# Prompt scores of a sparse-attention decoder step: three fp32r passes over rounded parts, two heads at a time, in place of plain fp32

## The chip, the core and the metric

The kernel runs on one core of a Trainium2 chip. A core has TensorE (matrix products, the profile's PE; its weight loads are PEld), VectorE (DVE), ScalarE (ACT), GpSimd (POOL) and SyncE (SP, which starts transfers). Each engine works through its own list in order and meets the others at semaphores. SBUF is the on-chip memory of 128 partitions; PSUM holds what TensorE writes, here in eight banks of 128 x 512 fp32. The metric is the device time of one execution in microseconds (us).

## What is computed

One layer of a decoder over 512 prompt tokens and 8 x 4 sample tokens: a norm, one input projection, sparse attention in three branches, a gated mixer beside it, output projections and a final norm. The change touches the selected and the window branch of the prompt. Cut to those (8 heads of 64, in 2 groups with a key each; with 512 prompt tokens both branches are plain causal attention):

```python
q5 = q.reshape(B, Tq, KV_HEADS, HPG, dh) * (dh ** -0.5)
s = jnp.einsum('bqgjd,bqgnkd->bgjqnk', q5, kg)     # selected keys
p = masked_softmax(s, msel)
o_sel = jnp.einsum('bgjqm,bgqmd->bqgjd', p, vg)
s = jnp.einsum('bqgjd,bkgd->bgjqk', q5, kw)        # window keys
p = masked_softmax(s, mw)
o_win = jnp.einsum('bgjqk,bkgd->bqgjd', p, vw)
```

Everything is given and returned in fp32.

## The kernel before

TensorE's main work is the projections: tiles of 128 x 272 or 128 x 256 (line 1629). Their operands have been split into a rounded part (hi, in the type fp32r) and the rest (lo), and each product is three fp32r passes, hi x hi, hi x lo, lo x hi. ScalarE makes the hi parts of weights (line 951), VectorE the lo parts (line 1214).

The order of all engines' work comes from one list, ORDER, made by `plan()`. Every engine walks the list and takes from each step what is its own, so a step's place in the list is its place in each engine's queue. `main(n)` puts the next n projection groups there, with the hi and lo steps of the weights that come later.

The steps around the change, in the order of the list:

- `kt` and `qkS` (the sample tokens' keys, two rounds q of three chunks c): four transposes each (line 1838), put into SBUF in turn by ScalarE (line 1084) and VectorE (line 1401), then the scores of the chunk (line 1852). There are two PSUM banks t0 and t1 for transposed data, used in turn, so a third `kt` waits until the first has been copied out.
- `s_pv`, `s_out`: the sample tokens' product with the values; `s_out` copies it (line 1471), turns it (line 1902) and multiplies it into za in eight small operations on VectorE (line 1478).
- `cs`, `cx`, `cn`: the compressed branch of one tile of 128 prompt tokens: scores (line 1909) and their maximum, the exponential on ScalarE (line 1108), the norm (lines 1497 to 1504).
- The prompt's units u = 0 to 15: four to each tile i of 128 queries, each with 4 heads of one branch, against (i + 1) x 128 keys. `ps` makes the scores of two heads, one of each group, in two calls a unit (line 1936): fp32 products over 64 rows, rows 0 to 63 for group 0 and 64 to 127 for group 1, each into its own of three PSUM banks. VectorE adds the mask and takes the maximum (line 1524), ScalarE takes the exponentials (`px`, line 1122), VectorE divides by the sums (`pn`, lines 1535, 1538, 1540), TensorE turns the result (`pt`, line 1943), VectorE or ScalarE copies it out (lines 1511 and 1115), and TensorE multiplies it with the values (`pp`, line 1950).

Between these, main groups fill TensorE's list. A call of `ps` is allowed to write a bank when the mask step three scores earlier is done (`p_masked`). In the listing, `S` are the three score banks, `TB` is t0 and t1, `qT` and `kT` are the turned queries and keys.

Of the kernel before, what the change touches and what calls it, by code (L numbers as in the profile page):

```python
# [14 lines left out]
F32 = mybir.dt.float32  # L15
F32R = mybir.dt.float32r
I32 = mybir.dt.int32
U32 = mybir.dt.uint32
ALU = mybir.AluOpType
# [3 lines left out]
P = 128  # L23
D = 1024
KD = D // P
TP, NB, TQ = 512, 8, 4
TS = NB * TQ
T = TP + TS
NT = TP // P
HALF = T // 2  # L30
G, J, H, DH = 2, 4, 8, 64
# [102 lines left out]
PARAMS = {}  # L134
# [17 lines left out]
NCH = 10  # L152
# [19 lines left out]
def plan():  # L172
    order, groups = [], []
    for s, (name, kind, _, _) in enumerate(SLOTS):
        if kind in ("tm", "wo"):
            tiles = [("main", s, i, 0) for i in range(NT)]
            if s == 0:
                a, b = tiles, [("main", 1, i, 0) for i in range(NT)]
# [83 lines left out]
    for c in range(1, NCH):  # L262
# [11 lines left out]
        s, after = take()  # L274
# [5 lines left out]
    for q in range(NQ):  # L280
        for c in range(3):
            order += [("kt", q, c, b) for b in range(QB)]
            main(AFTER_KEYS[c])
            order += [("qkS", q, c)]
        for n, step in enumerate(("s_max", "s_turn", "s_imp", "s_mask", "s_exp", "s_scale")):
            if (q, step) == (NQ - 1, "s_scale"):
                order += [("cs", 0)]
            order += [(step, q)]
            main(AFTER_STEP[q][n])
        order += [("s_pv", q), ("s_out", q)]  # L290
# [13 lines left out]
            pending.append(("pp", u, kt))  # L304
            products(2)

    order += [("cx", 0)]
    for u, (i, g, y) in enumerate(units):
        n = u % 4
        order += [("ps", u, 0)]  # L310
        if u:
            order += [("pn", u - 1)]
            main(min(1, limit - state["n"]))
            order += [("ps", u, 1)]
            main(min(AFTER_SCORES[u] - 1, limit - state["n"]))
        else:
            main(AFTER_FIRST_SCORES)
            order += [("cn", 0), ("ps", 0, 1)]
            main(min(AFTER_SCORES[u], limit - state["n"]))
        if n == 1:  # L320
            order += [("cv", i, 0), ("cv", i, 1)]
        if u:
            turn_unit(u - 1)
        if n == 0:
            order += [("ct", i, 0), ("ct", i, 1)]
        order += [("px", u)]
        if n == 0:
            products(0)
            order += [("oz", i - 1)] if i else []
        if i < NT - 1 and n:  # L330
            order += [(("cs", "cx", "cn")[n - 1], i + 1)]
    order += [("pn", len(units) - 1)]
    main(min(BEFORE_LAST_PRODUCTS, limit - state["n"]))
    turn_unit(len(units) - 1)
# [9 lines left out]
    while state["n"] < len(groups):  # L344
        s = groups[state["n"]]
# [54 lines left out]
T_USE, T_AT = [], {}  # L400
# [69 lines left out]
def nsa_gmlp_layer(nc, x_p, x_s, ck_cmp, cv_cmp, ck_sel, cv_sel, ck_win, cv_win, pages, w_in, w1k, w1v, w_sp,  # L470
# [4 lines left out]
    with ctx:  # L475
        def sb(name, shape, dt=F32):
            return ctx.enter_context(nc.sbuf_tensor(name, shape, dt))

        def sem(name):
            return ctx.enter_context(nc.semaphore(name))  # L480
# [6 lines left out]
        sg = sb("sg", [P, 4, T])  # L487
        za = sb("za", [P, 4, T])
        cst = sb("cst", [P, NC_CONST])
        prm = sb("prm", [P, N_PARAM])  # L490
        wsT = sb("wsT", [P, 4, P])
        w_bd = sb("w_bd", [TS, 4, TS])
        kcT = sb("kcT", [P, NB, NCS])
# [21 lines left out]
        def placed(name, col, shape, dt=F32):  # L515
            return nc.alloc_sbuf_tensor_at(name, shape, dt, offset=at0 + 4 * col)

        qT = placed("qT", 0, [P, J, TP])
        kT = placed("kT", 2048, [P, 2, TP])
        v_tok = placed("v_tok", 4096, [P, 2, NT + 1, P])  # L520
        U = placed("U", 5376, [P, 13832])
        x_hi, x_lo = placed("x_hi", 0, [P, 8, T], F32R), placed("x_lo", 4352, [P, 8, T], F32R)
# [46 lines left out]
        def sig_at(b, d):  # L569
# [44 lines left out]
        p_scored, p_bias, p_masked, p_exp, p_scaled = (sem("p_scored"), sem("p_bias"), sem("p_masked"), sem("p_exp"),  # L614
                                                       sem("p_scaled"))
        mix_ready = sem("mix_ready")
        m_sum, m_hi, m_lo = sem("m_sum"), sem("m_hi"), sem("m_lo")
        f_ssq, f_ms, f_root, f_out = sem("f_ssq"), sem("f_ms"), sem("f_root"), sem("f_out")
        f_inv, f_part, f_sum, f_out_act = sem("f_inv"), sem("f_part"), sem("f_sum"), sem("f_out_act")
# [19 lines left out]
        def wait_evacuated(eng, t):  # L639

            e = T_USE[t]
            eng.wait_ge(t_act if e == "act" else t_dve, count(T_USE, t + 1, e))
# [25 lines left out]
        def tok(i):  # L668
            return slice(i * P, (i + 1) * P) if i < NT else slice(TP, T)
# [253 lines left out]
        def _(act):  # L923
            for s in ORDER:
                kind = s[0]
# [113 lines left out]
                elif kind == "qT":  # L1039
                    i = s[1]  # L1040
                    act.wait_ge(t_done, t + 1)
                    nc.scalar.copy(qT[:, :, tok(i)], TB[t % 2][:, :].rearrange("p (j n) -> p j n", j=J)).then_inc(t_act, 1)
                elif kind == "lnr":
                    act.wait_ge(var_ready, NT + 1)
                    nc.scalar.activation(st[:, 25:30], st[:, 20:25], ACT.Sqrt).then_inc(std_ready, 1)
# [105 lines left out]
        def _(dve):  # L1151
# [24 lines left out]
            for s in ORDER:  # L1176
# [88 lines left out]
                elif kind == "ln":  # L1265
# [5 lines left out]
                    seq(v.bn_aggr(st[0:r, 106:108], st[0:r, 100:106]))  # L1271
                    seq(v.tensor_copy(st[0:r, 15 + i:16 + i], st[0:r, 106:107]))
                    v.tensor_scalar(st[0:r, 20 + i:21 + i], st[0:r, 107:108], EPS, None, ALU.add).then_inc(var_ready, 1)
                elif kind == "ln2":
                    i = s[1]
                    if i == 0:
# [343 lines left out]
        def _(pe):  # L1620
# [11 lines left out]
            for s in ORDER:  # L1632
# [292 lines left out]
                elif kind == "ps":  # L1925
# [3 lines left out]
                    for g in range(G):  # L1929
                        k = J * u + 2 * jj + g  # L1930
                        if k >= 3:
                            pe.wait_ge(p_masked, k - 2)
                        if k == 0:
                            pe.wait_ge(s_exp, NQ)
                        r = slice(64 * g, 64 * g + 64)
                        mm(S[k % 3][:, 0:n], qT[r, 2 * jh + jj, tok(i)], kT[r, y, 0:n], start=True, stop=True).then_inc(p_scored, 1)  # L1936
                elif kind == "pt":
                    u, kt = s[1], s[2]
                    if kt == 0:
# [73 lines left out]
```

## Time and profile before

| | |
|---|---|
| median of 3 runs | 622.74 us (622.61 to 623.9) |
| the profiled execution's own time | 622.7 us |
| its span, first to last instruction | 621.0 us |
| PE busy | 585.7 us, 94% of the span |
| DVE busy | 344.1 us, 55% |
| ACT busy | 248.2 us, 40% |
| granted TensorE clock, mean | 0.983 of 2.4 GHz |

The rows further down come from one profiled execution. "Busy" of PE is a union of modelled matmul times, which overlap in the pipeline; the pace of matmuls is better read from the distance of their starts. In the rows an fp32 product shows as two MATMUL records and an fp32r product as one. Names read out<-moving,stationary; `U` is a large shared region that holds probabilities, copies and loads by turns.

### The profile page before, as it was taken

The numbers are of one execution on the slowest core, as the hardware profiler recorded it, in microseconds if no ns is written. First come the engines' busy times: TensorE is split into PE (matmuls) and PEld (weight loads), VectorE is DVE, ScalarE is ACT, GpSimd is POOL, SyncE is SP. The second block draws the span as 40 slices with busy tenths as digits, with TensorE's granted clock in tenths as the row PEclk, the third lists the DMA queues.
The fourth block names the chain that finished last, engine by engine and source line by source line (L and its number), as shares of the span: only waits on it lengthen the run. The fifth ranks groups of instructions, "written<-read, shape, count | busy, mean of one in ns | idle before, by whom it ended". The sixth has DMA issues, their size and how long they took to land.

```text
span 621.0 us, 12850 instructions
## 1 busy us (share of the span) xinstructions
PE 585.7 (94%) x5262; PEld 519.9 (84%) x5262; DVE 344.1 (55%) x846; ACT 248.2 (40%) x557; POOL 77.1 (12%) x129
## 2 busy tenths in 40 slices
PE   7899999999899999988999999999999999997993
PEld 5899999999788997977888887666577899997992
DVE  5632213787687653353373756767655457762265
ACT  5543345447133434332331544435453352231333
POOL 0025431121011124504200000000000000000000
PEclk9999999999889999989999999999999999998998
DMA  9347723351353244924521220201111423306103
GB/s 309 136 139 231 237 69 135 137 193 62 103 170 135 72 136 137 334 73 148 225 84 55 68 69 2 69 1 35 35 34 35 143 70 103 102 2 237 35 2 144
DMA packets 45709, 70.02 MB, mean 113 GB/s; under 512 B 4178, under 2 KB 36114, under 8 KB 45395
## 3 DMA queue, kind: packets, MB, share of 16 engines
q1 hardware_dynamic: 38016, 44.85, 22.7%
q0 software_dynamic: 6912, 23.24, 11.0%
q10 hardware_dynamic: 722, 1.12, 0.5%
q8 instruction: 42, 0.69, 0.4%
q14 instruction: 17, 0.13, 0.1%
HBM read 65.23 MB, written 8.13 MB: 118 GB/s over the span
## 4 chain that ended last, share of the span: by engine, by line
PE 66%; DVE 8%; issue 2%; ACT 2%; DMA 1%; SPq 0%; ACTq 0%; DVEq 0%
PE m L1629 39%; PE s L1936 4%; PE o L1950 4%; PE t L1943 3%; PE s L1811 2%; PE s L1812 2%; PE s L1814 2%; PE t L1775 2%; PE t L1838 1%; DVE w_lo L1214 1%; PE o L1897 1%; DMA U<-in_x_p 1%; PE s L1790 1%; DVE xt_sb L1369 1%; PE s L1852 1%
## 5 line engine op out<-in xcount | busy, mean ns | idle before, releaser
L1629 PE MATMUL m<-h_hi,w_hi 128*128 128x272 f32 x448 | 134.6, 300 | 0.5 <-DVE w_lo L1214 0.5
L1629 PE MATMUL m<-h_hi,w_lo 128*128 128x272 f32 x448 | 129.8, 290 | 0.0
L1629 PE MATMUL m<-h_lo,w_hi 128*128 128x272 f32 x448 | 129.5, 289 | 0.0
L1629 PE MATMUL m<-w_hi,h_hi 128*128 128x256 f32 (+2 forms) x360 | 105.5, 293 | 4.2 <-DVE U L1577 2.0
L1629 PE MATMUL m<-w_hi,h_lo 128*128 128x256 f32 (+2 forms) x360 | 102.9, 286 | 0.0
L1629 PE MATMUL m<-w_lo,h_hi 128*128 128x256 f32 (+2 forms) x360 | 102.9, 286 | 0.0
L1629 PEld LDWEIGHTS m<-h_hi,w_hi 128*128 128x128 f32 x448 | 84.9, 190 | 10.6 <-issue 8.0
L1214 DVE TENSOR_TENSOR w_lo<-raw,w_hi 128x1024 fp32r<-128x1024 f32 (+2 forms) x62 | 71.1, 1154 | 35.3 <-ACT w_hi L951 35.2
L1629 PEld LDWEIGHTS m<-h_lo,w_hi 128*128 128x128 f32 x448 | 85.2, 190 | 0.0
L1629 PEld LDWEIGHTS m<-h_hi,w_lo 128*128 128x128 f32 x448 | 85.1, 190 | 0.0
L1629 PEld LDWEIGHTS m<-w_hi,h_hi 128*128 128x128 f32 (+1 forms) x360 | 68.8, 191 | 5.9 <-DVE U L1577 2.3
L1629 PEld LDWEIGHTS m<-w_lo,h_hi 128*128 128x128 f32 (+1 forms) x360 | 69.1, 192 | 0.1
L1629 PEld LDWEIGHTS m<-w_hi,h_lo 128*128 128x128 f32 (+1 forms) x360 | 68.9, 191 | 0.1
L951 ACT CAST w_hi<-raw 128x1024 fp32r<-128x1024 f32 (+2 forms) x62 | 61.0, 990 | 0.4 <-DMA raw<-in_w_in 0.4
L1369 DVE TENSOR_TENSOR xt_sb<-t,xt_sb 64x512 fp32r<-64x512 f32 x64 | 44.1, 689 | 9.9 <-PE s L1814 5.1
L1066 ACT CAST xt_sb<-t 64x512 fp32r<-64x512 f32 x56 | 32.5, 581 | 37.2 <-PE t L1775 36.0
L1032 ACT ACTIVATE U<-m 128x272 f32<-128x272 f32 x32 | 12.7, 397 | 71.4 <-PE m L1629 71.4
L1524 DVE CUSTOM_DVE_ANT_0 U<-s,cst 128x128 f32<-128x128 f32 (+3 forms) x64 | 28.8, 487 | 18.8 <-PE s L1936 18.7
L1629 PE MATMUL m<-x_hi,w_lo 128*128 128x272 f32 x128 | 36.8, 288 | 0.0
L1629 PE MATMUL m<-x_hi,w_hi 128*128 128x272 f32 x128 | 36.8, 287 | 0.0
L1629 PE MATMUL m<-x_lo,w_hi 128*128 128x272 f32 x128 | 36.8, 287 | 0.0
L1122 ACT ACTIVATE U<-U,st 128x128 f32<-128x128 f32 (+3 forms) x64 | 35.1, 552 | 1.4 <-DVE st L1528 1.4
(294 smaller groups left out, 968.1 us busy)
## 6 DMA issues: line engine op xcount, KB each, us to landing
raw<-in_w_in SPq DMA_DIRECT2D x36, 512.0 KB, 3.6
U<-in_x_p SPq DMA_DIRECT2D x8, 512.0 KB, 7.0
raw<-in_w_o SPq DMA_DIRECT2D x8, 512.0 KB, 3.9
raw<-in_w_in SPq DMA_DIRECT2D x8, 256.0 KB, 3.3
U<-in_ck_win POOLq DMA_DIRECT2D x8, 256.0 KB, 3.4
U<-in_cv_win POOLq DMA_DIRECT2D x8, 256.0 KB, 6.2
raw<-in_w_pa SPq DMA_DIRECT2D x8, 256.0 KB, 4.1
raw<-in_w_pb SPq DMA_DIRECT2D x4, 512.0 KB, 3.3
```

What stands on the lines that cost most here:

```text
L951: ins = nc.scalar.copy(hi, x)
L1032: nc.scalar.activation(sig_at(int(name[1] == "B"), d)[:, s[3] * HALF:(s[3] + 1) * HALF], m[:, 0:HALF], ACT.Tanh, scale=0.5).then_inc(main_ ...
L1066: ins = nc.scalar.copy(turned(xt_hi, r, g, b), TB[t % 2][64 * g:64 * g + 64, :].rearrange("p (q o n) -> p q o n", q=4, o=2))
L1122: ins = nc.scalar.activation(pb[:, u % 2, j, 0:n], pb[:, u % 2, j, 0:n], ACT.Exp, bias=st[:, m + 4 + j:m + 5 + j], scale=SCALE, accum_out= ...
L1214: ins = v.tensor_tensor(lo, x, hi.bitcast(F32), ALU.subtract)
L1369: ins = v.tensor_tensor(turned(xt_lo, r, g, b), TB[(t + m - n) % 2][64 * g:64 * g + 64, :].rearrange("p (q o n) -> p q o n", q=4, o=2), tu ...
L1524: v.tensor_tensor_reduce(pb[:, u % 2, a, 0:n], S[k % 3][:, 0:n], cs("causal")[:, 512 - n:512], 1.0, -3e38, ALU.add, ALU.max, st[:, m + a:m ...
L1629: ins = mm(out, lhs(a, k), rhs(b, k), start=(k == 0 and a + b == 0), stop=(k == n - 1 and a == 1))
L1775: ins = pe.transpose(tb[:, q * P:(q + 1) * P], x[:, (2 * q + r) * P:(2 * q + r + 1) * P], ident)
L1936: mm(S[k % 3][:, 0:n], qT[r, 2 * jh + jj, tok(i)], kT[r, y, 0:n], start=True, stop=True).then_inc(p_scored, 1)
L1943: ins = pe.transpose(tb[:, (2 * g + jj) * P:(2 * g + jj + 1) * P], pb[:, u % 2, a, kt * P:(kt + 1) * P], ident)
L1950: ins = mm(O[64 * g:64 * g + 64, 256 * jh:256 * jh + 256], v_tok[:, y, k, g * DH:(g + 1) * DH], ptb[:, PT_AT[("pt", u, k)] % NPT, 256 * g: ...
```

## The change

Queries and keys of the prompt are split like the weights. For keys, a step `ks` stands once in the list, behind `qkS` of round 1, chunk 0: ScalarE writes the rounded k_hi, VectorE the rest k_lo over kT. For queries, a step `qs` stands once for each tile of 128 tokens: for tile 0 behind `cx` 0, for the others in the third unit of the tile before, behind its `cx`; ScalarE writes q_hi, VectorE q_lo over qT. `ps` then makes the two heads of a call in three passes, q_hi k_hi, q_lo k_hi, q_hi k_lo, and each pass does group 0 and group 1 one behind the other.

```diff
@@ -282,6 +282,8 @@
             order += [("kt", q, c, b) for b in range(QB)]
             main(AFTER_KEYS[c])
             order += [("qkS", q, c)]
+            if (q, c) == (1, 0):
+                order += [("ks",)]
         for n, step in enumerate(("s_max", "s_turn", "s_imp", "s_mask", "s_exp", "s_scale")):
             if (q, step) == (NQ - 1, "s_scale"):
                 order += [("cs", 0)]
@@ -304,7 +306,7 @@
             pending.append(("pp", u, kt))
             products(2)
 
-    order += [("cx", 0)]
+    order += [("cx", 0), ("qs", 0)]
     for u, (i, g, y) in enumerate(units):
         n = u % 4
         order += [("ps", u, 0)]
@@ -329,6 +331,7 @@
             order += [("oz", i - 1)] if i else []
         if i < NT - 1 and n:
             order += [(("cs", "cx", "cn")[n - 1], i + 1)]
+            order += [("qs", i + 1)] if n == 2 else []
     order += [("pn", len(units) - 1)]
     main(min(BEFORE_LAST_PRODUCTS, limit - state["n"]))
     turn_unit(len(units) - 1)
@@ -487,7 +490,9 @@
         sg = sb("sg", [P, 4, T])
         za = sb("za", [P, 4, T])
         cst = sb("cst", [P, NC_CONST])
+        prm_at = -(-nc.sbuf_base // 32) * 32
         prm = sb("prm", [P, N_PARAM])
+        wsT_at = -(-nc.sbuf_base // 32) * 32
         wsT = sb("wsT", [P, 4, P])
         w_bd = sb("w_bd", [TS, 4, TS])
         kcT = sb("kcT", [P, NB, NCS])
@@ -517,6 +522,10 @@
 
         qT = placed("qT", 0, [P, J, TP])
         kT = placed("kT", 2048, [P, 2, TP])
+        q_hi = [nc.alloc_sbuf_tensor_at("q_hi0", [P, J, P], F32R, offset=wsT_at),
+                nc.alloc_sbuf_tensor_at("q_hi1", [P, J, P], F32R, offset=prm_at + 4 * PARAMS["v_g"][0])]
+        q_lo = placed("q_lo", 0, [P, J, TP], F32R)
+        k_hi, k_lo = placed("k_hi", 3072, [P, 2, TP], F32R), placed("k_lo", 2048, [P, 2, TP], F32R)
         v_tok = placed("v_tok", 4096, [P, 2, NT + 1, P])
         U = placed("U", 5376, [P, 13832])
         x_hi, x_lo = placed("x_hi", 0, [P, 8, T], F32R), placed("x_lo", 4352, [P, 8, T], F32R)
@@ -614,6 +623,7 @@
         p_scored, p_bias, p_masked, p_exp, p_scaled = (sem("p_scored"), sem("p_bias"), sem("p_masked"), sem("p_exp"),
                                                        sem("p_scaled"))
         mix_ready = sem("mix_ready")
+        q_hi_done, q_lo_done, k_hi_done, k_lo_done = sem("q_hi_done"), sem("q_lo_done"), sem("k_hi_done"), sem("k_lo_done")
         m_sum, m_hi, m_lo = sem("m_sum"), sem("m_hi"), sem("m_lo")
         f_ssq, f_ms, f_root, f_out = sem("f_ssq"), sem("f_ms"), sem("f_root"), sem("f_out")
         f_inv, f_part, f_sum, f_out_act = sem("f_inv"), sem("f_part"), sem("f_sum"), sem("f_out_act")
@@ -1040,6 +1050,20 @@
                     i = s[1]
                     act.wait_ge(t_done, t + 1)
                     nc.scalar.copy(qT[:, :, tok(i)], TB[t % 2][:, :].rearrange("p (j n) -> p j n", j=J)).then_inc(t_act, 1)
+                elif kind == "ks":
+                    act.wait_ge(hid_sum, NCH)
+                    for y in range(2):
+                        ins = nc.scalar.copy(k_hi[:, y, :], kT[:, y, :])
+                    ins.then_inc(k_hi_done, 1)
+                elif kind == "qs":
+                    i = s[1]
+                    if i >= 2:
+                        act.wait_ge(p_scored, 16 * (i - 1))
+                    elif i == 0:
+                        wait_evacuated(act, T_AT[("sp", NT)])
+                    else:
+                        act.wait_ge(vn_ready, NT + 1)
+                    nc.scalar.copy(q_hi[i % 2][:, :, :], qT[:, :, tok(i)]).then_inc(q_hi_done, 1)
                 elif kind == "lnr":
                     act.wait_ge(var_ready, NT + 1)
                     nc.scalar.activation(st[:, 25:30], st[:, 20:25], ACT.Sqrt).then_inc(std_ready, 1)
@@ -1271,6 +1295,16 @@
                     seq(v.bn_aggr(st[0:r, 106:108], st[0:r, 100:106]))
                     seq(v.tensor_copy(st[0:r, 15 + i:16 + i], st[0:r, 106:107]))
                     v.tensor_scalar(st[0:r, 20 + i:21 + i], st[0:r, 107:108], EPS, None, ALU.add).then_inc(var_ready, 1)
+                elif kind == "ks":
+                    dve.wait_ge(k_hi_done, 1)
+                    for y in range(2):
+                        ins = v.tensor_tensor(k_lo[:, y, :], kT[:, y, :], k_hi[:, y, :].bitcast(F32), ALU.subtract)
+                    ins.then_inc(k_lo_done, 1)
+                elif kind == "qs":
+                    i = s[1]
+                    dve.wait_ge(q_hi_done, i + 1)
+                    wait_evacuated(dve, T_AT[("cs", i)])
+                    v.tensor_tensor(q_lo[:, :, tok(i)], qT[:, :, tok(i)], q_hi[i % 2][:, :, :].bitcast(F32), ALU.subtract).then_inc(q_lo_done, 1)
                 elif kind == "ln2":
                     i = s[1]
                     if i == 0:
@@ -1932,8 +1966,19 @@
                             pe.wait_ge(p_masked, k - 2)
                         if k == 0:
                             pe.wait_ge(s_exp, NQ)
-                        r = slice(64 * g, 64 * g + 64)
-                        mm(S[k % 3][:, 0:n], qT[r, 2 * jh + jj, tok(i)], kT[r, y, 0:n], start=True, stop=True).then_inc(p_scored, 1)
+                            pe.wait_ge(k_hi_done, 1)
+                            pe.wait_ge(k_lo_done, 1)
+                    if jj == 0 and u % 4 == 0:
+                        pe.wait_ge(q_hi_done, i + 1)
+                        pe.wait_ge(q_lo_done, i + 1)
+                    j = 2 * jh + jj
+                    for a, b in ((0, 0), (1, 0), (0, 1)):
+                        for g in range(G):
+                            r = slice(64 * g, 64 * g + 64)
+                            q_part = q_lo[r, j, tok(i)] if a else q_hi[i % 2][r, j, :]
+                            ins = mm(S[(J * u + 2 * jj + g) % 3][:, 0:n], q_part, (k_hi, k_lo)[b][r, y, 0:n], start=(a + b == 0), stop=(b == 1))
+                            if b:
+                                ins.then_inc(p_scored, 1)
                 elif kind == "pt":
                     u, kt = s[1], s[2]
                     if kt == 0:
```

What this makes of VectorE's list around the sample tokens' second key chunk, before (tmp, sg and w_lo belong to a main group; U<-t is a `kt` copy):

```order
L1401 COPY U<-t 128x512 x2
L1329 SCALAR_TENSOR_TENSOR tmp<-tmp,m 128x272
L1331 SCALAR_TENSOR_TENSOR sg<-sg,tmp 128x272
L1214 TENSOR_TENSOR w_lo<-raw,w_hi 128x4x256
L1401 COPY U<-t 128x512 x2
```

and now:

```order
L1435 COPY U<-t 128x512 x2
L1363 SCALAR_TENSOR_TENSOR tmp<-tmp,m 128x272
L1365 SCALAR_TENSOR_TENSOR sg<-sg,tmp 128x272
L1238 TENSOR_TENSOR w_lo<-raw,w_hi 128x4x256
L1301 TENSOR_TENSOR k_lo<-kT,k_hi 128x512 x2
L1435 COPY U<-t 128x512 x2
```

Two subtractions now stand ahead of the chunk's first copy; ScalarE has two casts (k_hi<-kT) at the same place.

VectorE's list at the first score of the prompt, before (L1478 is `s_out`, the rows named ISA are the mask and maximum):

```order
L1471 COPY o_row<-o 128x128
L1478 SCALAR_TENSOR_TENSOR za<-t,za 64x16 x8
L1524 ISA U,st<-s,cst 128x128
L1524 ISA st 128x1
```

and now:

```order
L1505 COPY o_row<-o 128x128
L1512 SCALAR_TENSOR_TENSOR za<-t,za 64x16 x8
L1307 TENSOR_TENSOR q_lo<-qT,q_hi_51 128x4x128
L1558 ISA U,st<-s,cst 128x128
L1558 ISA st 128x1
```

The subtraction for tile 0 stands behind `s_out` and ahead of the first mask.

VectorE's list in the third unit of tile 2, from the copy before its norm (U,st<-s,cst is the mask of the next unit, st<-st and the four TENSOR_SCALAR are `pn`), before:

```order
L1511 COPY U<-t 128x512
L1524 ISA U,st<-s,cst 128x384
L1524 ISA st 128x1
L1524 ISA U,st<-s,cst 128x384
L1524 ISA st 128x1
L1535 RECIPROCAL st<-st 128x4
L1538 TENSOR_TENSOR st<-st,gate 128x4
L1540 TENSOR_SCALAR U<-U,st 128x384 x4
```

and now:

```order
L1545 COPY U<-t 128x512
L1307 TENSOR_TENSOR q_lo<-qT,q_hi_52 128x4x128
L1558 ISA U,st<-s,cst 128x384
L1558 ISA st 128x1
L1558 ISA U,st<-s,cst 128x384
L1558 ISA st 128x1
L1569 RECIPROCAL st<-st 128x4
L1572 TENSOR_TENSOR st<-st,gate 128x4
L1574 TENSOR_SCALAR U<-U,st 128x384 x4
```

The subtraction waits for ScalarE's q_hi, which stands behind the unit's exponentials (`px`) and `cx`, and the next unit's masks now stand behind it.

## Rows read from the trace of the kernel before

**Rows 1.** The page, busy time, share of the span and instructions of each engine.

```profile
PE 585.7 (94%) x5262; PEld 519.9 (84%) x5262; DVE 344.1 (55%) x846; ACT 248.2 (40%) x557; POOL 77.1 (12%) x129
```

**Rows 2.** Timeline of PE at one score call against 512 keys: start, us, engine, line, operation, names, shapes.

```profile
444.02 0.70 PE L1936 MATMUL s<-kT,qT 64*128 64x512 f32 x2
...
444.55 0.60 PE L1936 MATMUL s<-kT,qT 64*128 64x512 f32 x2
445.07 0.64 PE L1923 MATMUL o<-U,vcp 31*64 31x512 f32 x1
```

**Rows 3.** Timeline of PE, second and 24th matmul of a main group.

```profile
441.03 0.29 PE L1629 MATMUL m<-h_lo,w_hi 128*128 128x272 f32 x1
...
443.80 0.29 PE L1629 MATMUL m<-h_hi,w_lo 128*128 128x272 f32 x1
```

**Rows 4.** Groups by shape on DVE and ACT: count, busy us, mean ns, idle before.

```profile
L1214 DVE TENSOR_TENSOR w_lo<-raw,w_hi 128x512 fp32r<-128x512 f32 x8 | 5.1, 680 | 0.0
...
L951 ACT CAST w_hi<-raw 128x512 fp32r<-128x512 f32 x8 | 4.5, 616 | 0.0
```

**Rows 5.** Timeline at the place of `ks`; in brackets idle time and what ended it.

```profile
289.27 1.22 DVE L1214 TENSOR_TENSOR w_lo<-raw,w_hi 128x1024 fp32r<-128x1024 f32 x1
...
290.40 0.68 DVE L1401 COPY U<-t 128x512 f32<-128x512 f32 x1
...
291.14 0.66 PE L1838 MATMUL t<-cst,U 128*128 128x128 f32 x4 [1.15 <-DVE U L1401]
```

**Rows 6.** Timeline at the prompt's first score.

```profile
330.39 0.49 PE L1936 MATMUL s<-kT,qT 64*128 64x128 f32 x4
330.50 0.88 DVE L1478 SCALAR_TENSOR_TENSOR za<-t,za 64x16 f32<-64x16 f32 x8 [0.48 <-PE t L1902]
```

**Rows 7.** Timeline at the third unit of tile 0.

```profile
353.31 0.29 DVE L1524 CUSTOM_DVE_ANT_0 U<-s,cst 128x128 f32<-128x128 f32 x1 [0.40 <-PE s L1936]
...
354.82 0.40 ACT L1108 ACTIVATE U<-U 128x248 f32<-128x248 f32 x1
354.95 0.18 DVE L1535 RECIPROCAL st<-st 128x4 f32<-128x4 f32 x1 [1.13 <-ACT U L1122]
...
355.36 0.88 DVE L1540 TENSOR_SCALAR U<-U,st 128x128 f32<-128x128 f32 x4
...
356.75 0.66 PE L1943 MATMUL t<-cst,U 128*128 128x128 f32 x4
```

**Rows 8.** Timeline at the third unit of tile 1.

```profile
387.23 0.40 ACT L1108 ACTIVATE U<-U 128x248 f32<-128x248 f32 x1
...
388.35 1.14 DVE L1540 TENSOR_SCALAR U<-U,st 128x256 f32<-128x256 f32 x4
...
390.89 0.66 PE L1943 MATMUL t<-cst,U 128*128 128x128 f32 x4
```

**Rows 9.** Timeline at the third unit of tile 2.

```profile
421.48 0.56 DVE L1524 CUSTOM_DVE_ANT_0 U<-s,cst 128x384 f32<-128x384 f32 x1 [2.01 <-PE s L1936]
...
422.84 0.40 ACT L1108 ACTIVATE U<-U 128x248 f32<-128x248 f32 x1
422.97 0.18 DVE L1535 RECIPROCAL st<-st 128x4 f32<-128x4 f32 x1 [0.45 <-ACT U L1122]
...
423.38 1.41 DVE L1540 TENSOR_SCALAR U<-U,st 128x384 f32<-128x384 f32 x4
...
425.35 0.66 PE L1943 MATMUL t<-cst,U 128*128 128x128 f32 x4
...
427.74 0.42 PEld L1943 LDWEIGHTS t<-cst,U 128*128 128x128 f32 x4 [0.44 <-DVE U L1511]
```

**Rows 10.** A wait of PE; stretches: busy time of each engine, granted clock, DMA.

```profile
164.85 2.39 PE L1790 MATMUL s<-U,za 128*128 128x62 f32 x16 [1.91 <-issue]
...
166.20:176.40 10.20, 10.20 (x51) 9.76 (x51) 4.54 (x9) 0.31 (x1) 0.00 (x0) 0.50 0.00 0
...
275.50:278.80 3.30, 3.30 (x39) 2.49 (x40) 0.69 (x1) 0.00 (x0) 0.00 (x0) 0.50 0.02 5
```

## The prediction, made before the changed kernel was run

> **What bounds the kernel now.** I read the page first: TensorE is busy for 585.7 us of a span of 621.0 [rows 1]. So I take it that time taken off TensorE comes off the end, and time that TensorE is made to wait is added to it, unless something near by gives it back. Then I read the timeline of all engines from the sample tokens' second key round to the last prompt unit, since the change touches nothing earlier. For each place where a new operation stands, the reader is to see two things: when VectorE and ScalarE are free in the trace of before, and when TensorE comes to the first thing that waits for them. Last I read the stretches with the granted clock.
>
> **What the passes give.** Before, a call of `ps` against 512 keys shows four fp32 records. The first two run within 0.70 us, so the two groups of 64 rows already run side by side [rows 2]; the "side by side" of the change is no new gain. From 444.02 the second pair starts after 0.53 us and the next work after 1.05. A main group streams 272 columns in (443.80 - 441.03)/22 = 0.126 us [rows 3]; at 2.4 GHz that is 0.113 us for the columns and 0.012 around each pass. An fp32 record of 512 columns that took two turns would stream 1024/2.4 = 0.427 us; two of them are 0.85, and 0.20 us are left for the first weight load (0.53 - 0.43 = 0.11) and for the change back to full rows (0.10). I take a call before as 4n/2.4 ns + 0.20 us for n keys.
>
> After, a call is three passes of n columns. If the groups still run side by side, it costs 3n/2.4 ns + 3 x 0.012 + 0.20 us. It saves n/2.4 ns - 0.035 us: 0.179 us at 512, 0.125 at 384, 0.072 at 256. At 128 columns a pass streams for 0.053 us only, less than a weight load (0.11): then the loads set the pace, the passes take 0.11 + 0.11 + 0.053, the call with what is around it 0.48 against 0.42 before, 0.06 more. Each tile has 8 calls: 8 x (0.179 + 0.125 + 0.072 - 0.06) = 2.5 us saved. Bounds from the rows: with nothing around a pass and free loads at 128 columns, 8 x 1280/2.4 ns = 4.3 us; with 128-column passes at the pace of fp32 (0.107 each with no load hidden, 0.21), 0 at best there, and 2.5 + 0.5 - 2.6 = about 0. I take 2.5, since rows 3 is the same kind of pass.
>
> The Trainium skill, page "TensorE: Matmul & The Clock Gate", section "Back-to-back issue gap", gives a warm matmul N/2.4 + 2.5 ns. By it the 12 ns of rows 3 would be 2.5 and the saving some 0.7 us more (24 calls x 3 x 9.5 ns); the trace has 126 ns and not 116 for 272 columns, and I go by the trace.
>
> **What the splits cost.** A cast of 128 x 512 on ScalarE is 0.62 us, a subtraction of that size on VectorE 0.68 [rows 4]. There are six of each, 3.7 and 4.1 us, on engines busy 40% and 55% of the time. Their sum is not the price; where they stand is.
>
> *The keys (`ks`).* ScalarE ends its weight cast at 289.34 [rows 5]; two casts of keys bring it to some 290.4 (each starts 0.09 before the last one's end, as these rows do). VectorE ends w_lo at 290.49, so both are ready together; the two subtractions take it to 291.7. Its copy of the first transposed keys stood at 290.40 and now starts at 291.6, 1.2 us later. TensorE already waited 1.15 us for that copy [rows 5]. Nothing hides the rest: +1.2 us. Queued behind it on TensorE are the chunk's last two `kt` and a main group.
>
> *Tile 0 (`qs` 0).* ScalarE is free from 328.7 and casts in time. VectorE is in the eight small operations of `s_out` from 330.50 to 331.38, and TensorE scores at 330.39 beside them [rows 6]. Now the subtraction stands behind those eight: 331.3 to 332.0, and TensorE's first score, which waits for it, starts at 332.05. +1.65 us; two main groups queue behind the score.
>
> *Tile 1 (`qs` 1, third unit of tile 0).* VectorE did the next unit's masks at 353.31 while ScalarE worked, and then waited to 354.95 for the exponentials [rows 7]. Now it waits first: `cx` ends at 355.22, the cast at 355.75, the subtraction at 356.45; the masks (0.5 us) end at 356.9, and `pn`, which took 354.95 to 356.24, ends at 358.2. TensorE wanted its result at 356.75. +1.5 us.
>
> *Tile 2 (`qs` 2).* The same reckoning from `cx` at 387.23: cast to 388.15, subtraction to 388.86, masks (0.77 us) to 389.55. `pn` ended at 389.5 and now ends at 391.0, and TensorE comes for it at 390.89 [rows 8]. +0.15 us.
>
> *Tile 3 (`qs` 3).* `cx` ends at 423.24, the cast at 423.77, the subtraction at 424.48, the masks (421.48 to 422.52 before, 1.04 us) at 425.45, `pn` (1.82 us) at 427.3. TensorE wanted it at 425.35: +1.95. Then VectorE still has w_lo, the next two masks and a copy of transposed data, all about 2.5 us later than before, and TensorE's third `pt` of the unit, at 427.74, already waits for that copy [rows 9]. So the total here is +2.5, and it swallows what the two score calls ahead of it save, 0.25.
>
> Sum: -2.5 + 0.25 + 1.2 + 1.65 + 1.5 + 0.15 + 2.5 = +4.75 us. No DMA is added or moved past another.
>
> **The clock.** The trace has TensorE at half clock (0.50, that is 1.2 GHz) for 10.2 us behind a wait of 1.91 us, and for 3.3 us from 275.5, in thin work of the sample tokens [rows 10]. The change makes four waits of 1.5 to 2.5 us in thin stretches. A fall of 3.4 us costs 1.7 us where dense work stands behind it, less where TensorE waits for VectorE anyway. None, one, two or more may come; I take one, +1.7.
>
> The profiled execution took 622.7 us by itself, 1.7 more than its span, and the median of runs is 622.74, so the sum goes straight onto it: 622.7 + 4.75 + 1.7 = 629.1 us.
>
> **Rivals.**
> 1. *The splits are hidden, and the change pays.* It would be so if VectorE came to each subtraction early. For it: VectorE is busy little more than half the time. Against it: rows 5 to 9, where every one of the five stands right ahead of something that TensorE waits for. 622.7 - 2.5 to 4.3: 618.4 to 620.2.
> 2. *Partly hidden:* two or three of the waits come out at half size and no fall of the clock; about 622.7 - 3 + 3.5 = 623.2, from there up to 625.
> 3. *No pass at full pace below 256 columns.* The trace has no fp32r pass under 256 columns. If at 128 each streams at fp32's pace, 0.21 us instead of 0.11, that is 8 x 3 x 0.107 = 2.6 us more: 631.7.
> 4. *fp32r groups of 64 rows don't run side by side.* Six passes instead of three: 8 x (3 x 0.225 + 3 x 0.172 + 3 x 0.119 + 3 x 0.11) = 15 us more: 644. Rows 2 speak against it, for fp32.
> 5. *Weights of a pass are not loaded beside the running pass of the same rows.* Each of the second and third passes then waits 0.107 us more at 256 columns and above, 0.053 at 128: 24 x 0.214 + 8 x 0.107 = 6 us, 635.1. The second pair of rows 2 starts 0.53 us behind the first, which has room for one load and one stream, and the call ends 0.52 later, so the second load was hidden. The Trainium skill, "TensorE: Matmul & The Clock Gate", section "The mechanism", says that a weight load overlaps matmuls in flight only when its row group is another; by it rival 5 would hold, and the trace speaks against it.
>
> **How the numbers follow.** Forecast 0.70: without a fall of the clock 627.4 (0.2), with one 629.1 (0.3), with two or more 630 to 632 (0.2). Rival 1: 0.08. Rival 2: 0.08, of it 0.05 within 0.2% (1.25 us, about what a measurement here can tell from no change). Rival 3: 0.07. Rivals 4 and 5: 0.07 together. Slower by over 0.2%, that is above 624.0: 0.70 + 0.03 + 0.07 + 0.07, 0.87. Within 0.2%: 0.05. Faster: 0.08. For the range I leave out rivals 1, 4 and 5 and the lowest end of 2: from 624.5 to 633.
>
> **What would show it.** In the profile after: score calls at 512 keys in 0.88 us and at 128 in 0.48; TensorE's wait ahead of the second key chunk's third `kt` at 2.35 us, for VectorE; a wait of 1.6 us or more at the first score, for the subtraction; waits of 1.5 and 2 us at the third unit's `pt` of tiles 0 and 2, and next to none in tile 1; TensorE's stretch from the first score to the last unit longer, not shorter. The clock's row tells how many falls came. I am wrong if TensorE shows these waits no longer than before, if a pass at 512 columns takes under 0.2 us or more than 0.3, or if the time is below 624.

## The result: 630.63 us, slower

The changed kernel takes 630.63 us (median of 4 runs, 626.33 to 632.65), the kernel before 622.67 in the same session (4 runs, 620.79 to 623.90). The ratio is 1.0121, with a 95% interval of 1.0063 to 1.018: a loss of 1.2%, clear of the noise. The forecast was 629.1, from 624.5 to 633.0. The profiled execution took 630.28 us with a span of 628.5, which is 7.5 more than before, at a granted clock of 0.978 against 0.983.

The page of the changed kernel, busy time and span by engine, answers to [rows 1]:

```profile
PE 585.0 (93%) x5326; PEld 525.8 (84%) x5326; DVE 347.6 (55%) x852; ACT 251.3 (40%) x563; POOL 76.7 (12%) x129
```

TensorE is busy 0.7 us less. The passes save more than that, but matmuls at half clock last longer and add to the busy time again. In a span 7.5 us longer, it stands idle 8.2 us more. The waits are the first thing to look for.

The call against 512 keys in the trace of the changed kernel answers to [rows 2]:

```profile
453.18 0.50 PE L1979 MATMUL s<-k_hi,q_hi 64*128 64x512 f32 x2
...
453.52 0.39 PE L1979 MATMUL s<-k_hi,q_lo 64*128 64x512 f32 x2
...
453.75 0.39 PE L1979 MATMUL s<-k_lo,q_hi 64*128 64x512 f32 x2
...
454.07 0.65 PE L1957 MATMUL o<-U,vcp 31*64 31x512 f32 x2
```

From the start of the call to the next work it is 0.89 us, where [rows 2] have 1.05. Two matmuls stand in each row and a row starts every 0.23 to 0.34 us, so the two groups of 64 rows run side by side. By the same reading, over the calls in which TensorE doesn't wait, a call takes 0.480, 0.547, 0.724 and 0.894 us at 128, 256, 384 and 512 keys, after 0.422, 0.633, 0.846 and 1.060 before. That is 8 x (0.166 + 0.122 + 0.086 - 0.058) = 2.5 us saved over the four tiles.

The timeline at the two chunks of keys, in brackets the idle time and what ended it, answers to [rows 5]:

```profile
289.56 1.14 ACT L1056 CAST k_hi<-kT 128x512 fp32r<-128x512 f32 x2
...
290.73 1.29 DVE L1301 TENSOR_TENSOR k_lo<-kT,k_hi 128x512 fp32r<-128x512 f32 x2
...
291.94 0.69 DVE L1435 COPY U<-t 128x512 f32<-128x512 f32 x1
...
292.68 1.12 PE L1872 MATMUL t<-cst,U 128*128 128x128 f32 x6 [2.37 <-DVE U L1435]
```

VectorE does the two subtractions between w_lo and the copy that TensorE waits for, and TensorE's wait goes from 1.15 us to 2.37. The first score answers to [rows 6]:

```profile
333.62 0.87 DVE L1512 SCALAR_TENSOR_TENSOR za<-t,za 64x16 f32<-64x16 f32 x8 [0.49 <-PE t L1936]
...
334.52 0.69 DVE L1307 TENSOR_TENSOR q_lo<-qT,q_hi 128x512 fp32r<-128x512 f32 x1
...
335.36 0.33 PE L1979 MATMUL s<-k_hi,q_hi 64*128 64x128 f32 x2 [1.78 <-DVE q_lo L1307]
```

The eight small operations stand ahead of the subtraction, and the score, which did not wait before, waits 1.78 us. The next block shows three places one after the other: from 360.43 the third unit of tile 0, which answers to [rows 7], the row at 395.98 the third unit of tile 1 [rows 8], and from 431.09 that of tile 2 [rows 9]:

```profile
360.43 0.60 ACT L1066 CAST q_hi<-qT 128x512 fp32r<-128x512 f32 x1
...
361.06 0.69 DVE L1307 TENSOR_TENSOR q_lo<-qT,q_hi 128x512 fp32r<-128x512 f32 x1 [2.85 <-ACT q_hi L1066]
...
362.11 0.33 PE L1979 MATMUL s<-k_hi,q_hi 64*128 64x128 f32 x2 [0.38 <-DVE st L1558]
...
363.52 0.63 PE L1988 MATMUL t<-cst,U 128*128 128x128 f32 x4 [0.86 <-DVE U L1574]
...
395.98 0.69 DVE L1307 TENSOR_TENSOR q_lo<-qT,q_hi 128x512 fp32r<-128x512 f32 x1 [1.62 <-ACT q_hi L1066]
...
431.09 0.69 DVE L1307 TENSOR_TENSOR q_lo<-qT,q_hi 128x512 fp32r<-128x512 f32 x1 [4.31 <-ACT q_hi L1066]
...
432.40 0.44 PE L1979 MATMUL s<-k_hi,q_hi 64*128 64x384 f32 x2 [0.67 <-DVE st L1558]
...
434.61 0.63 PE L1988 MATMUL t<-cst,U 128*128 128x128 f32 x4 [1.42 <-DVE U L1574]
...
437.41 0.66 PE L1988 MATMUL t<-cst,U 128*128 128x128 f32 x4 [0.42 <-DVE U L1545]
```

Here VectorE, which is in order, sits at the subtraction until ScalarE has done the exponentials and the cast: 2.85, 1.62 and 4.31 us. The masks that it did in that time before come later. TensorE pays in up to three places of the same stretch: at a score, which waits for the masks (`st`), at `pt`, which waits for `pn` (L1574), and at the next `pt`, which waits for a copy (L1545).

Three of the stretches at half clock in the trace of the changed kernel (columns: stretch, length, busy time of PE, PEld, DVE, ACT and POOL, granted clock, DMA share, GB/s):

```profile
276.20:279.40 3.20, 3.20 (x38) 2.11 (x36) 0.69 (x1) 0.00 (x0) 0.00 (x0) 0.50 0.02 5
293.30:296.50 3.20, 3.20 (x16) 3.20 (x15) 0.69 (x1) 0.59 (x1) 2.59 (x4) 0.50 1.04 385
365.00:368.20 3.20, 3.20 (x18) 2.98 (x17) 2.80 (x14) 0.68 (x4) 0.00 (x0) 0.50 0.00 0
```

The first is also in [rows 10]. The other two are new: one behind the wait of 2.37 us, one behind the waits of 0.38 and 0.86. Time at half clock is 2 x (1 - mean clock) x span: 21.1 us in the profiled execution of before, 27.7 in that of after.

### The profile page after: what moved, and what is told of

It reads as the page before. It is cut to its first block, busy times and chain, and to the rows that moved or that the text cites. A ratio compares the mean times of both kernels' runs of the same rounds, so it can differ in the third digit from the quotient of the medians.

```text
span 628.5 us, 13029 instructions
## 1 busy us (share of the span) xinstructions
PE 585.0 (93%) x5326; PEld 525.8 (84%) x5326; DVE 347.6 (55%) x852; ACT 251.3 (40%) x563; POOL 76.7 (12%) x129
## 4 chain that ended last, share of the span: by engine, by line
PE 58%; DVE 7%; ACT 3%; issue 1%; DMA 1%; ACTq 0%; SPq 0%; DVEq 0%
PE m L1663 36%; PE o L1995 3%; PE t L1988 3%; PE s L1979 3%; PE t L1872 1%; PE s L1845 1%; PE s L1846 1%; PE s L1848 1%; DMA U<-in_x_p 1%; PE o L1931 1%; DVE w_lo L1238 1%; PE t L1809 1%; ACT U L1146 1%; PE s L1886 1%; PE o L1957 1%
## 5 line engine op out<-in xcount | busy, mean ns | idle before, releaser
L1238 DVE TENSOR_TENSOR w_lo<-raw,w_hi 128x1024 fp32r<-128x1024 f32 (+2 forms) x62 | 71.2, 1154 | 35.3 <-ACT w_hi L961 35.2
```

The lines of the kernel that those rows point to most:

```text
L1238: ins = v.tensor_tensor(lo, x, hi.bitcast(F32), ALU.subtract)
```

## The experiments

The theory: the passes give 2.5 us as forecast; the splits (the casts and subtractions) cost some 7 us, not by their own length but because each stands where VectorE is late for TensorE; and the clock's falls behind those waits cost the rest. The rivals were that the passes cost something themselves, and that something else in the change (the added engine work, the new orders) does. All comparisons are with the kernel before, run on the same chip (median 620.91 us over 29 runs for the first four kernels, 620.74 over 31 for the last four). Both are 1.8 to 1.9 us under the 622.67 that the changed kernel was measured against, and the expectations below were reckoned from 622.7: for e1_moved, e2_passes_alone, e5_keys_moved and e7_rest_moved, which came out below their stated ranges, that alone accounts for it.

### e1_moved: the same operations at other places

```diff
-            if (q, c) == (1, 0):
-                order += [("ks",)]
+            if (q, step) == (0, "s_imp"):
+                order += [("ks",)]
...
-        order += [("s_pv", q), ("s_out", q)]
+        order += [("s_pv", q)] + ([("qs", 0)] if q else []) + [("s_out", q)]
-    order += [("cx", 0), ("qs", 0)]
+    order += [("cx", 0)]
...
-            order += [("qs", i + 1)] if n == 2 else []
+            order += [("qs", i + 1)] if n == 1 else []
```

> The changed kernel with its splits at other places and nothing else changed: the keys' split behind s_imp of round 0, the split of tile 0's queries between s_pv and s_out of round 1, those of tiles 1 to 3 behind the tile's cs, one unit earlier. Theory (the splits cost by the waits that they put in front of TensorE, and by the falls of the clock behind these): the waits of 2.37, 1.78, about 1.8, 0.46 and 2.1 us go, but for some 0.3 us in tile 2; the calls keep their 0.48, 0.55, 0.72 and 0.89 us and save 2.6 us together. About 620.4 us, 619.5 to 621.5, two falls of the clock fewer than in the changed kernel. Rival (the splits cost by the load that they put on VectorE and ScalarE, wherever they stand): no better than 627. Rival (the falls of the clock have nothing to do with the waits): as many falls as in the changed kernel, 623 to 624.

Measured: 619.19 us (12 runs), ratio 0.9976, interval 0.9952 to 1.0000. The same casts, subtractions and passes, at other places, take 1.4% less than the changed kernel by the two ratios, some 9 us. So it is not the load on VectorE and ScalarE that costs, by which no better than 627 was to be had. The keys' place and the first score in the trace of this kernel:

```profile
290.58 1.09 PE L1872 MATMUL t<-cst,U 128*128 128x128 f32 x8 [1.16 <-DVE U L1435]
...
328.38 0.69 DVE L1307 TENSOR_TENSOR q_lo<-qT,q_hi 128x512 fp32r<-128x512 f32 x1 [2.04 <-ACT q_hi L1066]
...
329.88 0.33 PE L1979 MATMUL s<-k_hi,q_hi 64*128 64x128 f32 x2
```

The wait at the keys' place is what it was in [rows 5], and the score comes straight away. VectorE still waits 2.04 us for the cast, now at a place where TensorE wants nothing of it.

### e2_passes_alone: the passes without any split

No cast, subtraction or wait for them is left. The keys and queries are rounded where they are copied out of PSUM, and all three passes read the same rounded operands, so that the scores are three times the product.

```diff
-                            ins = mm(S[(J * u + 2 * jj + g) % 3][:, 0:n], q_part, (k_hi, k_lo)[b][r, y, 0:n], start=(a + b == 0), stop=(b == 1))
+                            ins = mm(S[(J * u + 2 * jj + g) % 3][:, 0:n], q_lo[r, j, tok(i)], k_lo[r, y, 0:n], start=(a + b == 0), stop=(b == 1))
```

> The three passes without any split: queries and keys are rounded where they are copied out of PSUM, and all three passes read these rounded tiles, so the scores are three times the product of the rounded parts. No ks, no qs, no wait for them. Theory: calls of the same length as in the changed kernel, none of its five waits, 622.7 - 2.6 = 620.1 us, 619 to 621. Rival (fp32r passes of 64 rows cost elsewhere, in the change of mode around a call): 622.7 or more.

Measured: 618.46 us (10 runs), ratio 0.9955, interval 0.9935 to 0.9975, so 2.5 us under before. The calls last 0.480, 0.546, 0.724 and 0.894 us, as in the changed kernel. The passes pay what their call lengths say; the interval is 1.6 to 4.0 us of gain, so a cost of theirs elsewhere, if there is one, is small.

### e3_fp32_scores: the splits without the passes

The casts stay, the subtractions are replaced by a `max` of the same size that the scores wait for in the same way, and the scores are the plain fp32 ones of before.

```diff
-                    v.tensor_tensor(q_lo[:, :, tok(i)], qT[:, :, tok(i)], q_hi[i % 2][:, :, :].bitcast(F32), ALU.subtract).then_inc(q_lo_done, 1)
+                    v.tensor_tensor(qT[:, :, tok(i)], qT[:, :, tok(i)], qT[:, :, tok(i)], ALU.max).then_inc(q_lo_done, 1)
...
+                        mm(S[(J * u + 2 * jj + g) % 3][:, 0:n], qT[r, j, tok(i)], kT[r, y, 0:n], start=True, stop=True).then_inc(p_scored, 1)
```

> The splits at their places in the changed kernel, with all waits for them, but scores by plain fp32 products as before: each subtraction is replaced by an operation of the same size that leaves queries and keys as they are. Theory: all five waits, none of the saving, so the changed kernel + 2.3 us: 632.9 us, 629 to 635 by how many falls of the clock come; score calls 0.42 to 1.06 us. Rival (part of the loss is from the passes): as slow as the changed kernel, 630.6, or faster.

Measured: 631.25 us (4 runs), ratio 1.0188, interval 1.0133 to 1.0243. The loss is in the splits, with no fp32r score in the kernel. The starts of the score calls in its trace, less those of before, give the price of each place by itself, since in both traces TensorE has the full clock from the first score to the last. They are 2.77 us later at the first score, 4.22 behind the third unit of tile 0, 4.46 behind that of tile 1 and 6.84 behind that of tile 2: steps of 1.45, 0.25 and 2.4 us, where the prediction has 1.5, 0.15 and 2.5. It told something more. Two waits, and the stretches behind them:

```profile
292.05 1.09 PE L1872 MATMUL t<-cst,U 128*128 128x128 f32 x8 [2.37 <-DVE U L1435]
...
333.16 0.49 PE L1977 MATMUL s<-kT,qT 64*128 64x128 f32 x4 [1.78 <-DVE qT L1307]
...
292.20:295.60 3.40, 3.40 (x29) 3.40 (x29) 0.69 (x1) 0.59 (x1) 2.79 (x5) 1.00 1.03 392
333.30:336.70 3.40, 3.40 (x29) 3.28 (x30) 2.80 (x10) 0.00 (x0) 0.00 (x0) 1.00 0.05 6
```

These two waits are those of the changed kernel to a hundredth. But the granted clock is 1.00 behind both, where the changed kernel has 0.50 behind the first. A fall behind such a wait is not certain.

### e4_group_first: one group's three passes, then the other's

In the moved kernel, the loops over passes and groups change places:

```diff
-                    for a, b in ((0, 0), (1, 0), (0, 1)):
-                        for g in range(G):
+                    for g in range(G):
+                        for a, b in ((0, 0), (1, 0), (0, 1)):
```

> The kernel with moved splits, and in a call all three passes of group 0 ahead of those of group 1, as the fp32 kernel had its two records of a group one behind the other. Theory (each half of the rows takes its matmuls from its own line, so the two groups run side by side in either order): the same as with passes by turns, 620.4 us, calls of 0.89 us at 512 keys. Rival (groups run side by side only where their passes stand next to each other in the program): only the last pass of group 0 and the first of group 1 can meet, five passes' time instead of three, 1.34 us at 512 keys, and 2 x 8 x (0.225 + 0.172 + 0.119 + 0.11) = 10 us more, 630.

Measured: 620.19 us (10 runs), ratio 0.9980, interval 0.9955 to 1.0004; not to be told from e1_moved. A call against 512 keys in its trace:

```profile
443.55 0.51 PE L1979 MATMUL s<-k_hi,q_hi 64*128 64x512 f32 x2
...
443.88 0.40 PE L1979 MATMUL s<-k_hi,q_lo 64*128 64x512 f32 x2
...
444.11 0.40 PE L1979 MATMUL s<-k_lo,q_hi 64*128 64x512 f32 x2
...
444.45 1.07 PE L1957 MATMUL o<-U,vcp 31*64 31x512 f32 x4
```

Three instructions of one group stand in the program ahead of the other's, and the trace still pairs them, by starts some 10 ns apart. The call takes 0.90 us. That the written order makes them run side by side is wrong.

### e5, e6 and e7: one move each

`e5_keys_moved` has only the first hunk of e1_moved (the keys), `e6_first_moved` only the second (tile 0's queries), `e7_rest_moved` only the third (`n == 2` to `n == 1`, tiles 1 to 3).

> The changed kernel with only the keys' split moved (behind s_imp of round 0). Theory: the wait of 2.37 us at the second chunk's third kt is 1.15 again, the other four stay; 1.2 us less than the changed kernel and the fall of the clock that stood behind it less likely: 628 to 629.5, 0.9% to 1.2% above before in fast runs. Rival (all waits go back to one engine's load): no gain, or another wait grows by as much.

> The changed kernel with only the split of tile 0's queries moved (between s_pv and s_out of round 1). Theory: no wait at the prompt's first score, where the changed kernel has 1.78 us; the other four as they were; about 1.8 us less, 628 to 629. Rival: the 0.68 us of the subtraction delays s_out by as much, and only 1.1 us come back.

> The changed kernel with only the splits of tiles 1 to 3 moved (behind cs, one unit earlier). Theory: the waits at the fourth unit's scores and pt of tiles 0 and 2 go (1.24 and 2.1 us and what follows), 0.3 us are left in tile 2's units; from the first score to the last 135.7 us as with all moved, against 140.3 in the changed kernel with a fall of the clock in it; the waits of 2.37 and 1.78 us stay: about 624 to 625.5. Rival (the fall in that stretch was not behind these waits): more than 138 us from first to last score.

Measured: 626.84 us (6 runs), 625.45 (10) and 623.31 (10); ratios 1.0084 (1.0051 to 1.0117), 1.0067 (1.0041 to 1.0094) and 1.0042 (1.0016 to 1.0068). None alone brings the time back. By these intervals only the third move is clear of the changed kernel's 1.0063 to 1.018; what each gives shows in the waits. They fall one by one: e5_keys_moved has 1.16 us at the keys and all others as in the changed kernel, e6_first_moved none at the first score, e7_rest_moved 0.32 us at a score and 0.36 at a `pt` in the units behind the moved splits.

In e6_first_moved TensorE's wait ahead of `s_out`'s turn stays at 0.51 us, as in the changed kernel, so the subtraction does not delay `s_out`, as that run's rival had it. Its time is below its expectation by 2.6 us, of which 1.9 is the lower median of before in these runs; for the rest there is its time at half clock, 21.9 us against the changed kernel's 28.9 (the table below). The stretch from first to last score in e7_rest_moved is 137.1 us and not 135.7, since a fall of the clock stands behind its first score.

The rows of e6_first_moved at the first score:

```profile
334.90 0.69 DVE L1307 TENSOR_TENSOR q_lo<-qT,q_hi 128x512 fp32r<-128x512 f32 x1 [2.04 <-ACT q_hi L1066]
335.68 0.29 DVE L1505 COPY o_row<-o 128x128 f32<-128x128 f32 x1
...
336.35 0.33 PE L1979 MATMUL s<-k_hi,q_hi 64*128 64x128 f32 x2
```

And two stretches of e7_rest_moved, behind the waits of 2.37 and 1.78 us that it keeps:

```profile
295.60:299.00 3.40, 3.40 (x17) 3.40 (x18) 0.69 (x1) 0.59 (x1) 2.79 (x5) 0.50 1.06 395
340.00:343.40 3.40, 3.40 (x17) 3.40 (x16) 1.85 (x6) 0.00 (x0) 0.00 (x0) 0.50 0.52 145
```

The clock fell in both, each a stretch where e3_fp32_scores, with the same waits, kept 1.00. e5_keys_moved has the wait of 1.78 us at the first score too, with the same instructions around it as the changed kernel. Its stretch behind that wait, and then the changed kernel's behind its own at 335.36:

```profile
332.53 0.33 PE L1979 MATMUL s<-k_hi,q_hi 64*128 64x128 f32 x2 [1.78 <-DVE q_lo L1307]
...
334.10:337.50 3.40, 3.40 (x17) 3.40 (x16) 2.09 (x6) 0.00 (x0) 0.00 (x0) 0.50 0.44 119
...
335.40:340.00 4.60, 4.60 (x39) 4.53 (x40) 2.99 (x10) 0.40 (x1) 0.00 (x0) 1.00 0.26 71
```

The same wait ahead of the same work was followed by a fall in one and by none in the other. This uncertainty in the clock blurs medians of 6 to 10 runs, so I took it out. Every run lists its span and its mean clock, and 2 x (1 - clock) x span is its time at half clock. A line through the 138 runs of all kernels, each kernel with its own level and all with one slope, gives 0.39 us lost per us at half clock and leaves 0.7 us of scatter. (A kernel's level is where its line stands, its time with the clock's part taken out.) The levels, as differences from before at equal time at half clock, and the mean time at half clock:

| kernel | level, us | at half clock, us |
|---|---|---|
| before | 0 | 20.1 |
| the change | +5.5 | 28.9 |
| e5_keys_moved | +4.0 | 23.7 |
| e6_first_moved | +3.8 | 21.9 |
| e7_rest_moved | +1.7 | 23.2 |
| e1_moved | -1.4 | 19.6 |
| e4_group_first | -1.1 | 20.7 |
| e8_early_casts | -1.4 | 21.2 |
| e2_passes_alone | -2.3 | 19.5 |
| e3_fp32_scores | +8.2 | 26.8 |

The moves add up: 1.5 (keys), 1.7 (tile 0) and 3.8 (tiles 1 to 3) make 7.0, and all three together give 6.9. The change less e3_fp32_scores is -2.7, which is the passes again. The levels rest on a fit: that of the changed kernel is known to about 0.7 us, each difference from it to about 0.9, and its 4 runs are compared with 60 of before from later runs. Without its own runs, its level would be 5.5 from the three single moves and e1_moved together, and 5.7 to 5.9 from e3_fp32_scores less the passes, which speaks against a shift between the two sets of runs. The waits in the traces are the direct reading, and agree.

### e8_early_casts: can the last waits go too?

The moved kernel, with the casts of tiles 1 to 3 as a step of their own a unit earlier, so that VectorE need not wait for them.

```diff
-        order += [("px", u)]
+        order += [("px", u)] + ([("qh", i + 1)] if n == 0 and i < NT - 1 else [])
...
-                elif kind == "qs":
+                elif kind == "qh":
```

> All splits moved as in the first run, and ScalarE's casts of tiles 1 to 3 taken one unit earlier still, behind the exponentials of the tile's first unit, so that VectorE's subtraction does not wait for the second unit's exponentials. Theory (what is left between this and the passes alone is VectorE held up behind ScalarE): from the first score to the last 134.8 us instead of 135.7, some 0.7 us less than the first run; with the spread of runs perhaps not to be told from it, but seen in the profile. Rival (it is the subtractions' own time on VectorE): 135.7 us again.

Measured: 620.05 us (12 runs), ratio 0.9987, interval 0.9968 to 1.0006. Of the two waits that e1_moved keeps, the one at a `pt` (0.38 us) is gone and the one at a score (0.32) stays. From the first score to the last it is 135.2 us, between the 134.8 expected and the 135.7 of e1_moved. Its time can't be told from that of e1_moved, so nothing is settled beyond that. Of all versions that compute the scores in full, e1_moved has the lowest median, 0.24% under before, with an interval that just reaches 1: the edge of what is measurable.

## Why the prediction came out as it did

The sign and the mechanism held, and the time was 1.5 us above the forecast. Step by step:

- *The passes*, -2.5 forecast. -2.5 by the call lengths, -2.5 by the median of e2_passes_alone. A call at 128 keys was put at 0.48 and took 0.480; at 512 it was put at 0.88 and took 0.894.
- *The keys*, +1.2 forecast, a wait of 2.35 us. 2.37 in the trace, +1.2; 1.5 by the level of e5_keys_moved.
- *Tile 0*, +1.65 forecast. The wait is 1.78 us; 1.7 by e6_first_moved.
- *Tile 1*, +1.5 forecast. Two waits, 0.38 + 0.86 us, and not one: the masks are waited for as well, which the working had not named. The score calls are 5.30 us later than before ahead of these waits and 6.74 behind them, +1.4.
- *Tile 2*, +0.15 forecast. The wait is 0.46 us, where [rows 8] have none: undersized by 0.3. In e3_fp32_scores it is 0.21. The difference is that the passes saved time just ahead of it, TensorE came earlier, and the wait swallowed that; the working reckoned this for tile 3 and not here.
- *Tile 3*, +2.5 forecast, its gain of 0.25 swallowed. 0.67 + 1.42 + 0.42 us of waits, of which [rows 9] already had 0.44 at another `pt`. The score calls are 7.30 us later than before ahead of this unit and 9.67 behind it, +2.4.
- *The sum of these* was +4.75 and is +5.5 by the fit, to about 0.7.
- *The clock*, +1.7 for one fall of 3.4 us. **This is the step that was mis-sized.** The profiled execution has two new falls, and over the runs the changed kernel spends 8.8 us more at half clock than before (28.9 against 20.1). At 0.39 us each that is 3.4, twice the forecast, and uncertain by about 1 us: the 4 runs lie between 22.5 and 35.3 us at half clock. So the number of falls was too low (8.8 us are 2.6 falls of 3.4) and the price of one too high (1.3 by the fit, not 1.7). The chances given (0.2 for none, 0.3 for one, 0.2 for more) put too little on more than one.

5.5 + 3.4 = 8.9 us above the 60 runs of before; the medians of the first measurement lie 630.63 - 622.67 = 8.0 apart, and the 4 runs of the changed kernel alone span 6.3. So some 2.4 us were missing in the forecast's terms, and part of how close it came is luck: the 4 runs of before, from which it was reckoned and against which it is set, have a median 1.8 us above that of the 60.

Of the rivals, the first (the splits are hidden) falls by the rows above: VectorE is idle 45% of the time, and every split is late all the same. Rival 2 falls too, since the waits came at full size and the level without the clock is +5.5 and not +0.5. Rival 3 (fp32's pace at 128 columns) falls by the call of 0.480 us. Rival 4 falls by the pairs of rows. Rival 5 falls by the length of the calls: with no load hidden, a call at 512 would be 0.2 us longer than the 0.89 measured. In the call at 453.18 the load of the third pass's weights starts at 453.52, together with the second pass of the same rows, and the third pair starts 0.23 us behind the second, at 0.213 us of streaming (512/2.4 ns). The Trainium skill, "TensorE: Matmul & The Clock Gate", section "The mechanism", lets a load overlap matmuls in flight only when its row group is another, and ahead of that names the background weight buffer as a second way; the trace speaks against the first as the only one. The Trainium skill, "TensorE: Matmul & The Clock Gate", section "Back-to-back issue gap", has N/2.4 + 2.5 ns, by which a pass at 512 columns would be, as an estimate, 0.216 us. From the second pair to the third the trace has 0.118, 0.175 and 0.233 us at 256, 384 and 512 columns, which is 11, 15 and 20 ns above the streaming; the 12 ns of the working held at 256 and were a little short above.

Three places of the recorded working are faulty or lack a row, though none moves the forecast. The end of ScalarE's weight cast, 289.34, is said to stand in rows 5 and does not; it is this row of the trace of before:

```profile
288.30 1.04 ACT L951 CAST w_hi<-raw 128x1024 fp32r<-128x1024 f32 x1
```

The lower bound of the passes' gain is wrong: with 128-column passes at fp32's pace and no load hidden, a call at 128 takes about 0.84 us, which is 3.4 us more than before over 8 calls, against 3.0 saved by the longer ones: a loss of 0.4, not "about 0". The masks of 0.77 us in tile 2 and of 1.04 in tile 3, and ScalarE's freedom from 328.7 in tile 0, have no row of their own among those shown.

## What to carry to other kernels

A new operation on an engine that is half idle costs what its place makes it cost: look up, for each, what that in-order engine does between the new operation and the next thing that the bound engine waits for. Here the same twelve operations cost 7.8 us of level at one set of places and 0.9 at another (the change and e1_moved against e2_passes_alone), decided by three edits of the order. A step that waits for another engine should not stand ahead of work that could be done in that wait. When waits are added in thin stretches, price the falls of the clock over many runs and not from one trace: they come in some executions and not in others, and here were about two fifths of the loss.

## What the runs showed of the hardware

- Two groups of 64 rows run side by side whatever the order of their instructions, in the two orders tried. In e4_group_first three of one group precede three of the other, and the call still takes 0.90 us against 0.89.
- An fp32r matmul of 64 rows is not slowed to fp32's pace at 128 columns. Each row group's second pass starts 0.164, 0.223, 0.281 and 0.337 us behind the first at 128, 256, 384 and 512 columns (medians of the changed kernel's eight calls of each size): 0.056 to 0.059 us for each further 128 columns, near 128/2.4 ns = 0.053, from 128 on. The second pair to the third is 0.11 us at 128 columns, the length of a weight load in the working. A usual call of that size:

```profile
342.06 0.33 PE L1979 MATMUL s<-k_hi,q_hi 64*128 64x128 f32 x2
342.23 0.27 PE L1979 MATMUL s<-k_hi,q_lo 64*128 64x128 f32 x2
342.34 0.28 PE L1979 MATMUL s<-k_lo,q_hi 64*128 64x128 f32 x2
```

- A fall of the clock does not follow every such wait. Behind the wait of 2.37 us at the keys the clock fell in the changed kernel, e6_first_moved and e7_rest_moved, and not in e3_fp32_scores; behind that of 1.78 us at the first score it fell in e5_keys_moved and e7_rest_moved, and not in the changed kernel and e3_fp32_scores. Why one execution falls and another does not stays open.
- A us at half clock costs 0.39 us by the fit and not 0.5. Where dense work stands behind, the price is nearer to a half: the fall of 3.4 us behind the first score of e5_keys_moved and of e7_rest_moved delays the next score call by some 1.5 us. That part of the rest lies beside waits that are there anyway would explain the lower mean, and was only argued.
